# MLP groups in two steps, open PSUM banks, a longer prompt MLP, weight loads in three lines, and pair sums of the norms on VectorE

## What was changed

The prompt MLP gets longer planned spans in all four layers (layer 1 ends at 940 instead of 888, layer 2 at 1505 instead of 1455, layer 3 at 2055 instead of 2015). The convolutions of layer 0 are split: the last two of the sample's four channel blocks (`c1`) are planned beside the sample's attention, and the attention stages start earlier. MLP groups of 8 matmuls may be parted after four, so that another thread's step can go between. In place of the fixed split of the banks, any group may take any of the eight while no heads are being scored. The scheduler gives MLP and modulation steps of TensorE 5 us of lateness in its order, and weight tiles are now laid into slots by the scheduler's times instead of the plan's. The loads of WA, WC and WB are three threads of GpSimd's program instead of one. The sums of pairs of squares for the norms go from GpSimd to VectorE.

```diff
@@ -18,6 +18,7 @@
 DEPTH = 4
 
 
+FILL = ("m1", "m2", "mf", "ada")
 COST = dict(pe=0.0, act=0.63, dve=0.8, pool=1.25, sp=0.1)
 
 
@@ -167,8 +168,10 @@
         if missing:
             blocked.setdefault(missing[0], []).append(n)
             return
-        ready = max([over.get(x, 0.0) for x in book.needs.get(s, ()) if book.by[x] != s] + [book.planned[s] - early, 0.0])
-        heads[n[0]][n] = (ready, book.planned[s])
+        times = [(over.get(x, 0.0), spare if n[0] == "pe" and book.by[x][0] != "pe" else 0.0) for x in book.needs.get(s, ()) if book.by[x] != s]
+        soonest = max(book.planned[s] - early, 0.0)
+        fill = n[0] == "pe" and any(x[0] in FILL for x in made.get(s, made.get(s[:2] + (s[2] + 1,), ())))
+        heads[n[0]][n] = (max([t for t, _ in times] + [soonest]), max([t + d for t, d in times] + [soonest]), book.planned[s] + (after_ if fill else 0.0))
 
     for n in lanes:
         settle(n)
@@ -177,7 +180,7 @@
         for e, hs in heads.items():
             if hs:
                 c = clock[e]
-                n = min(hs, key=lambda n: (max(hs[n][0], c + 0.1), hs[n][1], n))
+                n = min(hs, key=lambda n: (max(hs[n][1], c + 0.1), hs[n][2], n))
                 t = max(hs[n][0], c)
                 if best is None or t < best[0]:
                     best = (t, e, n)
@@ -272,10 +275,10 @@
 
 MM = 1.73
 SPAN = dict(
-    q0=(47.0, 118.0), c0=(118.0, 196.0), h0P=(128.0, 165.0), o0P=(194.0, 214.0), h0S=(196.0, 372.0),
-    mP=((228.0, 390.0), (655.0, 888.0), (1235.0, 1455.0), (1770.0, 2015.0)),
+    q0=(47.0, 118.0), c0=(117.0, 160.0), c1=(162.0, 205.0), h0P=(124.0, 160.0), o0P=(178.0, 200.0), h0S=(164.0, 350.0),
+    mP=((212.0, 385.0), (655.0, 940.0), (1225.0, 1505.0), (1765.0, 2055.0)),
     mS=((392.0, 655.0), (945.0, 1222.0), (1495.0, 1765.0), (2045.0, 2266.0)),
-    aP=(None, (408.0, 632.0), (925.0, 1190.0), (1490.0, 1740.0)),
+    aP=(None, (408.0, 632.0), (958.0, 1190.0), (1522.0, 1740.0)),
     aS=(None, (655.0, 925.0), (1222.0, 1485.0), (1765.0, 2040.0)),
     aA=((12.0, 41.0), (280.0, 360.0), (820.0, 910.0), (1380.0, 1470.0)),
     aB=((88.0, 120.0), (420.0, 560.0), (960.0, 1100.0), (1530.0, 1650.0)),
@@ -347,14 +350,11 @@
         else:
             st += [(("v", G.name, 0, vt), 1.75) for vt in range(G.nt)]
     lay(T, SPAN["q0"], st)
-    st = []
-    for j in range(4):
-        for G in (GP, GS):
-            for k in range(G.nb):
-                st += [(("cx", G.name, 0, j, k, w), MM) for w in range(2)]
-        for G in (GP, GS):
-            st += [(("cb", G.name, 0, j, k, 2), MM) for k in range(G.nb)]
-    lay(T, SPAN["c0"], st)
+    def conv_steps(G, j):
+        return [(("cx", G.name, 0, j, k, w), MM) for k in range(G.nb) for w in range(2)] + [(("cb", G.name, 0, j, k, 2), MM) for k in range(G.nb)]
+
+    for key, order in (("c0", ((GP, 0), (GP, 1), (GS, 0), (GS, 1), (GP, 2), (GP, 3))), ("c1", ((GS, 2), (GS, 3)))):
+        lay(T, SPAN[key], [x for G, j in order for x in conv_steps(G, j)])
 
     def heads_P(l):
         s = []
@@ -515,15 +515,19 @@
                 break
 
         if n < rounds:
-            base, over = schedule(book, early)
-            due = base
+            base, over = schedule(book, early, spare, fill)
+            due, when = base, dict(T)
+            for k in T:
+                s = book.by.get(k) or book.by.get(k + (0,)) or book.by.get(k + (0, 0))
+                if s in base:
+                    when[k] = base[s] - (0.9 if k[0][0] == "m" else 0.0)
 
     return nc, book, rings
 
 
-def program(T, counted, placed, due, over):
+def program(T, when, counted, placed, due, over):
     nc = bass.Bass("TRN2", target_bir_lowering=False)
-    loads, slot = tiles(T)
+    loads, slot = tiles(when)
 
     def din(name, shape):
         return nc.dram_tensor(name, list(shape), F32, kind="ExternalInput").ap()
@@ -817,8 +821,11 @@
         def qk_order(G, l):
             return sorted([(w, k, j) for w in range(2) for k in range(G.nb) for j in range(4)], key=lambda x: T[("qk", G.name, l) + x])
 
-        def zone_mlp(G, l, t):
-            return ALLB if G.name == "S" and t > (SPAN["aP"][l + 1][1] + 8.0 if l < 3 else SPAN["mP"][3][1] + 8.0) else MLB
+        scoring = set()
+
+        def zone(attention):
+
+            return (ATT if attention else MLB) if scoring else ALLB
 
         NORMS = [(G, l, w, k) for l in range(DEPTH) for w in (1, 2) for G in (GP, GS) for k in range(G.nb)]
 
@@ -863,22 +870,26 @@
                         t0 = m1_time(T, G, l, q, t, k, j)
                         yield t0
                         lab = ("m1", g, l, q, t, k, j)
-                        b, before = banks.take(zone_mlp(G, l, t0), t0 + 3.6, lab, ("hid",) + lab[1:])
+                        b, before = banks.take(zone(False), t0 + 3.6, lab, ("hid",) + lab[1:])
                         for w in after("pe", *before, ("tile", "m1", g, l, q, t), *h_ready(G, l, 2, k)):
                             pe.wait_ge(*w)
                         wt = tile("m1", g, l, q, t)
                         for kc in range(8):
+                            if kc == 4:
+                                yield t0 + MM / 2
                             i = mm(bank(b), wt[:, kc, j * 128:(j + 1) * 128], hT[:, kc, blk(G.tbs[k])], kc == 0, kc == 7)
                         i.then_inc(*done("hidden in PSUM", *lab))
 
             def mlp_second(G, l, q, n, k, due, lab):
 
                 g = G.name
-                b, before = banks.take(zone_mlp(G, l, due), due + 3.0, lab, ("ym",) + lab[1:])
+                b, before = banks.take(zone(False), due + 3.0, lab, ("ym",) + lab[1:])
                 for w in after("pe", *before, ("tile", "m2", g, l, q, n // 2), *[("hid", g, l, q, t, k, j) for t in range(4) for j in range(2)]):
                     pe.wait_ge(*w)
                 wt, hid = tile("m2", g, l, q, n // 2), MM_[g, l].hid[q % 2]
                 for kc in range(8):
+                    if kc == 4:
+                        yield due + MM / 2
                     i = mm(bank(b), wt[:, kc, n % 2 * 128:n % 2 * 128 + 128], hid[:, kc, k * 512:(k + 1) * 512], kc == 0, kc == 7)
                 i.then_inc(*done("MLP output in PSUM", *lab))
 
@@ -896,12 +907,12 @@
                             for k in range(G.nb):
                                 due = t0 + (j * G.nb + k) * MM
                                 yield due
-                                mlp_second(G, l, q, 2 * t + j, k, due, ("m2", g, l, q, t, k, j))
+                                yield from mlp_second(G, l, q, 2 * t + j, k, due, ("m2", g, l, q, t, k, j))
                 for k in range(G.nb):
                     for n in range(8):
                         due = T["mf", g, l, k, n]
                         yield due
-                        mlp_second(G, l, 3, n, k, due, ("mf", g, l, k, n))
+                        yield from mlp_second(G, l, 3, n, k, due, ("mf", g, l, k, n))
 
             def out_proj(G, l):
                 g, m = G.name, AM[G.name, l]
...
@@ -960,12 +971,11 @@
 
             def conv_groups(G, l, j):
                 own = "PS" if l == 0 else G.name
-                zone = ATT if l == 2 and (G.name == "P" or j == 0) else MLB
                 for k in range(G.nb):
                     for x in range(2):
                         yield T["cx", G.name, l, j, k, x]
                         lab = ("cx", G.name, l, j, k, x)
-                        b, before = banks.take(zone, T["cx", G.name, l, j, k, x] + 3.2, lab, ("cg" if x == 0 else "ub",) + lab[1:5])
+                        b, before = banks.take(zone(False), T["cx", G.name, l, j, k, x] + 3.2, lab, ("cg" if x == 0 else "ub",) + lab[1:5])
                         for w in after("pe", *before, ("tile", "wx", own, l, j), *h_ready(G, l, 1, k)):
                             pe.wait_ge(*w)
                         wt = tile("wx", own, l, j)
@@ -993,6 +1003,7 @@
                 for j in range(4):
                     for s in range(2):
                         yield T["h", "P", l, j, s]
+                        scoring.add(("P", l))
                         lab = (l, j, s)
                         sc, before = pair_banks(j * 2 + s, T["h", "P", l, j, s] + 2.0, ("eps",) + lab, ("epx",) + lab)
                         for w in after("pe", *before, ("qkn", "P", l, 0, 0, j), ("qkc", l, j)):
@@ -1020,6 +1031,7 @@
                                 i = mm(bank(4 + a)[:, s * 256:(s + 1) * 256], m.vo(s * 2 + c, 2 * j + a),
                                        p[:, a * 512 + c * 256:a * 512 + (c + 1) * 256], c == 0, c == 1, True)
                         i.then_inc(*done("attention sums in PSUM", "epv", l, j, s))
+                scoring.discard(("P", l))
 
             def even_S_scores(l):
                 m, n_ = AM["S", l], 0
@@ -1717,6 +1735,15 @@
                         dve.scalar_tensor_tensor(out=A[:, l, :, :], in0=mod[:, l, n0:n0 + 8, :], scalar=1.0,
```

(48 more changed lines are left out.)

24 lines of the change are left out of this document (15 added, 9 removed).

## What the kernel has to compute

```
for l in range(4):
    shift, scale, gate (x2) = split(silu(c) @ ada_w[l] + ada_b[l])
    h = rms_norm(y, norm1_g[l]) * (1 + scale1) + shift1
    if l % 2 == 0:                      # even: gated conv || attention
        bg, cg, xa, q, k, v = split(h @ even_w_in)
        a = bg * conv3(cg * xa)
        q, k = head-wise rms_norm(q), rms_norm(k)
        att = softmax(q k^T * s + bias) v     # P: 256 keys; S: 8x16 neighbourhood + 256 cached keys
        mix = concat(a, att) @ even_w_out
    else:                               # odd: pooling || latent attention
        u, q_lat, kv_lat, kpe = split(h @ odd_w_in)
        q, k, v from normed latents; att over 256 (P) or 1,280 keys (S)
        mix = concat(pool(u), att) @ odd_w_out
    y = y + gate1 * mix
    h = rms_norm(y, norm2_g[l]) * (1 + scale2) + shift2
    y = y + gate2 * (relu(h @ mlp_w1)**2 @ mlp_w2)     # hidden width 4,096
```

## Where the time went without the edit

| | |
|---|---|
| median of 3 runs | 2477.7 us (2472.16 to 2712.05) |
| the profiled execution's own time | 2467.16 us |
| span of its slowest core, the one profiled (the 8 cores: 2446.8 to 2465.3 us) | 2465.3 us |
| TensorE busy | 2288.4 us, 93% |
| VectorE busy | 1165.4 us, 47% |
| ScalarE busy | 1148.6 us, 47% |
| GpSimd busy | 501.5 us, 20% |
| share of TensorE in the chain that ended last | 79% |
| moved by DMA | 267.73 MB, mean 109 GB/s |
| pair sums on GpSimd (128x512 bf16) | 96, mean 1201 ns, 115.3 us |

### One profiled run, no edit

The page is one execution under the profiler, slowest core; times in us unless marked ns, Lnnn a source line. Parts: engine busy times, 40 slices in busy tenths (PEclk is TensorE's granted clock), DMA queues, the critical chain, the costliest instruction groups (busy, mean ns, idle before and its releaser), DMA issues.

```text
span 2465.3 us, 38788 instructions; the slowest of 8 cores (2446.8 to 2465.3 us)
## 1 busy us (share of the span) xinstructions
PE 2288.4 (93%) x13050; PEld 1094.0 (44%) x13050; DVE 1165.4 (47%) x1848; ACT 1148.6 (47%) x1853; POOL 501.5 (20%) x783
## 2 busy tenths in 40 slices
PE   3698799899999999899999999999999999989999
PEld 1353344345444544344444544444544455434444
DVE  1445555554447532253445545566444673325443
ACT  3653663442426467652323645565142655764110
POOL 3311112311124401131012210142111431002000
PEclk9899899999999999999999999999999999999999
DMA  9857487877664567279566666765865655532444
GB/s 200 155 76 122 89 132 116 134 129 118 111 110 83 92 108 118 39 125 171 92 119 106 123 102 110 135 113 104 141 107 91 106 96 97 83 80 43 78 77 111
DMA packets 89166, 267.73 MB, mean 109 GB/s; under 512 B 18192, under 2 KB 23696, under 8 KB 88976
## 3 DMA queue, kind: packets, MB, share of 16 engines
q0 software_dynamic: 76544, 245.17, 59.9%
q1 hardware_dynamic: 12432, 20.09, 2.4%
HBM read 492.41 MB, written 11.67 MB: 204 GB/s over the span
## 4 chain that ended last, share of the span: by engine, by line
PE 79%; DMA 7%; DVE 5%; issue 4%; ACT 4%; POOL 1%; ACTq 0%; DVEq 0%; POOLq 0%; SPq 0%
PE psall L832 78%; DMA WC<-even_w_in 2%; DVE NT L1738 1%; DMA WC<-odd_w_in 1%; DMA arena<-rpbx 1%; ACT RS L1416 1%; DMA WC<-even_w_out 1%; DVE yT L1756 1%; ACT arena L1655 1%; DMA WC<-mlp_w 1%; DMA yT<-xin 1%; DVE arena L1770 0%; DMA nak_out<-arena 0%; POOL SQn L2055 0%; ACT RS L1419 0%
## 5 line engine op out<-in xcount | busy, mean ns | idle before, releaser
L832 PE MATMUL psall<-arena 128*128 128x512 bf16 (+8 forms) x3960 | 802.3, 352 | 46.0 <-ACT arena L1507 11.5
L832 PE MATMUL psall<-hT,WC 128*128 128x512 bf16 x2608 | 615.8, 386 | 32.9 <-DVE yT L1756 8.3
L1756 DVE SCALAR_TENSOR_TENSOR yT<-psall,mod,yT 128x512 f32<-128x512 f32 x480 | 358.7, 749 | 411.6 <-PE psall L832 411.0
L832 PEld LDWEIGHTS psall<-arena 128*128 128x128 bf16 (+2 forms) x3960 | 346.9, 98 | 463.8 <-issue 121.1
L832 PE MATMUL psall<-hT,arena 128*128 128x512 bf16 x2072 | 471.0, 379 | 5.9 <-DVE arena L1770 2.9
L1405 ACT ACTIVATE arena<-psall 128x512 bf16<-128x512 f32 x384 | 228.5, 597 | 522.0 <-PE psall L832 518.3
L1770 DVE SCALAR_TENSOR_TENSOR arena<-psall,arena 128x512 bf16<-128x512 f32 x384 | 263.8, 690 | 413.6 <-ACT arena L1405 412.2
L832 PEld LDWEIGHTS psall<-hT,WC 128*128 128x128 bf16 x2608 | 252.0, 99 | 340.3 <-issue 64.9
L832 PE MATMUL psall<-arena,WC 128*128 128x512 bf16 x1408 | 328.5, 380 | 18.7 <-DVE yT L1756 9.4
L832 PEld LDWEIGHTS psall<-hT,arena 128*128 128x128 bf16 x2072 | 200.4, 98 | 244.9 <-issue 18.1
L1367 ACT ACTIVATE SQn<-yT 128x512 bf16<-128x512 f32 x192 | 118.8, 626 | 227.4 <-DVE yT L1756 166.3
(11 more groups left out here) (126 smaller groups left out, 1359.1 us busy)
## 6 DMA issues: line engine op xcount, KB each, us to landing
WC<-mlp_w POOLq DMA_DIRECT2D x128, 512.0 KB, 6.8
arena<-mlp_w POOLq DMA_DIRECT2D x128, 512.0 KB, 6.8
WC<-ada_w POOLq DMA_DIRECT2D x76, 512.0 KB, 8.6
WC<-even_w_in POOLq DMA_DIRECT2D x36, 512.0 KB, 10.2
arena<-ada_w POOLq DMA_DIRECT2D x20, 512.0 KB, 22.7
WC<-even_w_out POOLq DMA_DIRECT2D x16, 512.0 KB, 7.8
WC<-odd_w_in POOLq DMA_DIRECT2D x16, 512.0 KB, 11.8
WC<-odd_w_out POOLq DMA_DIRECT2D x16, 512.0 KB, 8.1
```

Source lines behind the costliest of these rows:

```text
L832: return pe.matmul(out, lhsT=lhsT, rhs=rhs, start=first, stop=last, skip_group_check=shared)
L1756: dve.scalar_tensor_tensor(out=yT[:, n, blk(tb)], in0=x, scalar=mod[:, l, gate + n, G.m:G.m + 1], in1=yT[:, n, blk(tb)], op0=ALU.mult, op1 ...
```

## Expected

TensorE, busy for 93% of the span, was taken to bound the kernel. From 2477.7 us, minus 35 (gaps beside attention), minus 8 (evictions, pair sums), plus 5 (late weights) gave 2440 us, with 2398 to 2482 holding it 8 times in 10.

## Measured

Run time went down by 2.5%.

The kernel after took 2413.98 us (median), against 2477.7 us before; the ratio is 0.9745 (95% interval 0.9701 to 0.9789), faster by 2.55%, or 63 us of 2477.7. In later runs beside the experiments the kernel before had medians of 2469.54 and 2467.93 us; against 2469.54 the gain is 55.6 us, still in the interval. Ratios compare only executions in which no die of the chip ran at a clearly lowered clock. The two profiled executions, 2467.16 and 2413.35 us, lie 54 us apart.

A forecast was written before the change was run, and what follows sets the result against it.

The forecast's parts named there:

- the gain lies in the gaps beside attention: Later TensorE gaps, where attention runs out of other work: 71 us idle plus 24 us of clock, counted as minus 35.
- Four stretches: 228 to 392, 945 to 1222, 1495 to 1765 and 2045 to 2266 us: TensorE idle 22.5, 17.4, 17.6 and 13.5 us.
- the 95: Idle time (71 us) and lowered clock (24 us) in the later attention gaps; somewhat over a third was counted as gain.
- layer 2's stretch: 1495 to 1765 us, 17.6 us of TensorE idle; the gaps of layer 2's attention were called hardly addressed.
- the longer prompt MLP fills the ends of the odd attention: Longer prompt MLP and delayed sample convolutions put matmuls near the ends of heads, where TensorE waits 15.2 us for normalised heads.
- the 35 us: Gain counted for filling the later gaps beside attention, somewhat over a third of 95 us.
- evictions and pair sums give 8 us: TensorE's waits after 124 us for evictions to the residual (20.9 us) and pair sums (6.0 us): minus 8.
- the two terms: Minus 35 us for the gaps beside attention, and minus 8 us for evictions to the residual and pair sums.
- the startup stays: First 118 us, where transfers set the pace: some 60 us of TensorE idle, left as it is.
- late weights cost 5 us: Loads issued by simulated times bring some weights late: plus 5 us.
- The way to the other side: Late weights, 0.15 us for some 330 loads (50 us), and VectorE pair sums delaying evictions; no gap filled: 2528 us.

## Looking back

### Why the prediction was right in place and wrong in its cause and size

**The main cause.** The MLP groups in two steps are the largest part of the gain. Put alone into the kernel before, they took it from 2467.93 to 2437.21 us (ratio 0.9879, interval 0.9855 to 0.9903), 30 us of the 55 to 63; taken out of the kernel after, they left a ratio of only 0.9931, 39 to 46 us slower. They act where ScalarE's exponentials pace the sample attention of layers 1 and 3. A round of two chunks of keys needs 2.23 us of exponentials and 1.73 us of TensorE; a whole MLP group stretched it to 3.46 us and used up the MLP before the heads were done: in layer 1 its last group ended at 992 us, the last exponential started at 1025 us. In the last 55 us of that attention TensorE was then busy for 41.9 us at a granted clock of 0.93. With half groups a round took 2.60 us; with them alone, the MLP lasted to 2.5 us before the last exponential and TensorE was busy for 53.7 of the last 55 us at 1.00. The Trainium skill (page "Perfetto Trace Analysis", section "Optimization Strategy") says that stretches with different bottlenecks may gain by being interleaved; the trace agrees: in the kernel before, TensorE was busy for 97.4 of 98 us while MLP stood between the heads of layer 1 (877 to 975 us), and for the said 41.9 of 55 us where it ran out. Both kernels interleave; the size of the filler's unit decided.

**That the gain lies in the gaps beside attention: right, but undersized.** Four stretches were named with 71 us of idle time and about 24 us lost to the clock, and somewhat over a third, 35 us, was counted. The idle time of about the same work is now 31 us, 40 less, and the clock's loss by the same reckoning some 15 us, 9 less: about half of the 95. The 9 us of clock are no net gain, though: elsewhere as much was lost again, and the mean clock of the profiled cores stayed at 0.984. Even layer 2's stretch, called hardly addressed, went from 17.6 to 9.9 us. What delaying the sample's convolutions gave in layer 0 (22.5 us idle before, 14.0 after) was not tried alone.

**That the longer prompt MLP fills the ends of the odd attention: wrong.** This is the step that failed. The longer spans alone made the kernel before slower (ratio 1.0079, interval 1.0061 to 1.0097), and its 80 exponentials of layer 1 still spread over 145.5 us, where they had taken 147.4. TensorE still took the MLP in groups of 8, and 25 us before the last exponential all but two of its 64 groups were done. The spans did matter inside the kernel after, 13 to 20 us with those of layers 1 and 3 set back, but most of what could be placed was a projection weight 8.6 us late in layer 3, not an empty end. The halved groups stood in the forecast as a help to the spans, with no share of their own in the 35 us; they were the cause, and alone gave 30 us.

**That evictions and pair sums give 8 us: undersized.** TensorE's waits for residual adds fell from 20.9 to 6.8 us, and the 6.0 us for pair sums after 124 us are gone, 20 us in all; those for the squared hidden, which were not counted, fell by 7.0 more. Part of these waits lies in the four stretches above, so the two terms overlap and their gains can't be added. With the old split of the banks put back into the kernel after, the waits for residual adds and the squared hidden were 43.0 instead of 11.2 us and the kernel took 26 to 34 us more (ratio 0.9883).

The parts do not add up: groups in two steps and open banks together gave the kernel before 0.9854, only some 6 us more than the groups alone. Two things in the traces differ. With the planned spans of before there was less to win: two banks and groups in two steps left 27.4 us of these two waits, whereas the long spans alone raised them from 32.3 to 40.2 us. So it seems to be the longer MLP beside attention, not the halved groups, for which two banks are too few. And of the 14 us by which opening the banks cut these waits, those for GpSimd's pair sums took back 7.3 (5.6 to 12.9 us) and those for late MLP weights 2.8. That VectorE's pair sums (median 422 ns against 1152 on GpSimd) help the open banks to pay is likely from this, but no run moved the pair sums alone. The long spans, the open banks and the halved groups were not run together without the rest either, and what the load lines, the scheduler's times for the slots, the lateness and layer 0's split are worth each was not tried: of the 55 to 63 us, the 18 to 26 beyond groups and banks are open as to their shares.

**That the startup stays: nearly right.** The waits for pair sums before 124 us were 35.2 us and are 35.1, though a sum takes a third of the time: something ahead of the sums sets them, probably the transfers (DMA engines 0.89 busy from 47 to 118 us before), which no run tested. At equal work the kernel after is some 6 us ahead at 119 us and 4 us behind at 228 us; which part brought either is open.

**That late weights cost 5 us: right in size, by luck.** TensorE's waits for transfers after 124 us went from 12.0 to 16.5 us. But those for the weight tiles in the slots (WC), which the new order of loads concerns, fell from 10.3 to 9.0 us; the rise is in small matrices of the odd layers (`PA` 1.7 to 4.3 us, `w_k_b` 0 to 3.0). The way to the other side, 0.15 us for each of some 330 loads, did not show: no run shows that price, and the profile lists 440 loads of the large weight tiles. VectorE took on the 96 pair sums (41.3 us in all), and TensorE's waits for its evictions fell all the same.

### What to carry to other kernels

Where one engine paces a stage and another fills its waits with independent work, compare a round with the filler in it to what the pacing engine needs; if the round is longer, cut the filler's unit before giving the stage more filler. Test planned lengths, grains and buffers one by one and in pairs: here the longer spans alone made the kernel slower, by 0.8%, and were worth 13 to 20 us in the whole, and the open banks were worth 26 to 34 us in the whole and 6 us with the halved groups alone.

### What the runs showed of the hardware that was not expected

In the last 55 us of layer 1's attention the granted clock had been 0.93 on average, a mixture of its levels of 1.2 and 2.4 GHz, behind waits of up to 2.7 us that came close together; with the waits filled it stood at 1.00, all at 2.4 GHz. Over the whole span this was no net gain on the cores that were profiled, 0.984 in both kernels: the clock fell elsewhere instead. The medians of the two dies rose, from 0.984 and 0.983 to 0.989 and 0.987.

TensorE's busy time can shrink without any matmul running faster: it fell by 11.1 us here, of which only about 4 us are clock. The rest is most likely the 56 fewer ends of unbroken pieces, each counted for some 0.16 us.

Parting a group of 8 matmuls into two fours with other matmuls between cost nothing that shows: four start 0.87 us after the last (908.58 - 907.71), half of the 1.73 us of eight.
